# Rotating the keys of a hybrid decoder layer: the sine product and the sum on VectorE instead of GpSimd

## The chip, the cores and the metric

The kernel runs on the 8 cores of one Trainium2 chip. Each core has a TensorE (matmul, PE in the profile, PEld for its weight loads), a VectorE (DVE), a ScalarE (ACT), a GpSimd (POOL) and a SyncE (SP), which here only issues the DMAs. The metric is the device time of the slowest core, in microseconds. The cores don't talk to each other: each computes 64 of the 512 tokens, from all keys and values, which every core computes for itself.

## The reference, cut to what matters

One layer of a hybrid trunk: an RMSNorm, one projection to queries, keys and values of two groups of heads and a gate path z, attention in both groups, an output projection, a gated embedding and a last RMSNorm. Queries and keys are rotated first:

```python
def partial_rope(x, cos, sin):
    half = ROPE_DIM // 2
    x1, x2, rest = x[..., :half], x[..., half:ROPE_DIM], x[..., ROPE_DIM:]
    c, s = cos.astype(x.dtype), sin.astype(x.dtype)
    return jnp.concatenate([x1 * c - x2 * s, x2 * c + x1 * s, rest], axis=-1)
...
u = rmsnorm(h, g_mix[i])
proj = jnp.einsum('bsd,de->bse', u, w_in[i])
mq, mk, mv, dq, dk, dv, z = jnp.split(proj, offsets, axis=-1)
...
y = jnp.concatenate([m_out, d_out], axis=-1) * jax.nn.silu(z)
h = h + jnp.einsum('bse,ed->bsd', y, w_out[i])
pe = jnp.einsum('bsk,kd->bsd', p[i], w_ple[i])
gate = jax.nn.sigmoid(jnp.einsum('bsd,de->bse', rmsnorm(h, g_ple[i]), w_ple_gate[i]))
h = h + gate * pe
```

D_MODEL is 1024, SEQ 512, HEAD_DIM 64, ROPE_DIM 16; there are 8 heads of one group and 4 pairs of the other, so 1024 key columns. All data are float32.

## The kernel before, in words

**High and low halves.** Every float32 operand of TensorE is split: ScalarE copies it to a rounded form (the high half), VectorE subtracts that from the original (the low half), and a product is three matmuls (high with high, high with low, low with high). For the weights, SyncE loads tiles of 128x1024 into `raw`, four buffers; `weights_hi(j)` on ScalarE (L637) and `weights_lo(j)` on VectorE (L921) write the halves of tile j into a ring of nine. The load of tile j waits until the low half of tile j - 4 is done, so VectorE's place in its queue sets when a load starts.

**Key tiles.** The 1024 key columns are eight tiles of 128 columns (two heads each), u = 0 to 7, each with all 512 tokens as free dimension. TensorE writes tile u into a PSUM bank (`KBANK`: kb0, kb1, kb0, kb1, ow, ow, ou, ou; L299 for the first two, L319 to L321 in `keys`). `rope_start(u)` on VectorE shuffles partitions from that bank into `shuf` (L930) and multiplies the bank by the cosine table into `rot` (L931), which frees the bank (`k_read`). `rope_finish(u)` on GpSimd multiplies `shuf` by the sine table (L1305) and adds it to `rot` (L1306; `roped`). `k_round(u)` on ScalarE (L643) makes the high half, `k_rest(u)` on VectorE (L935) the low half. `rot` and `shuf` have two buffers each. In the trace both are called arena, the tensor in which they lie.

**Queries, scores, probabilities.** The core's own queries come in two groups, i = 0 and 1: `own_sum` (L940), four transposes on TensorE (`own_turn`, L377), `q_start` on VectorE (L947, L948), `q_finish` on GpSimd (L1310, L1311), the high half on ScalarE (L657, L658) and `q_rest` on VectorE (L955). For each key tile follow `score(u)` (L390 to L392), `maxima` (L982), `exponentials` (L677), `reciprocals` (L987), for the first four `map_scale` (L994), `normalise` (L682), `turn_probs` (L402) and the halves of the turned probabilities (`probs_round`, L688; `probs_rest`, L998). `values(n, kt)` (L336 to L338) computes values; the second value group uses kb0 and kb1 again, so it waits for the keys 2 and 3 to be read. `own_chunk` (L348, L349) computes queries and z, `z_start` (L964) and `z_gate` (L662) the gate's start.

**Order.** Each engine has its own queue, written out by hand as a list of calls, and the queues meet only at semaphores. Nothing is reordered at run time: a waiting instruction holds back all behind it on its engine.

Of the kernel before, what the change touches and what calls it, by code (L numbers as in the profile page):

```python
# [64 lines left out]
def used_count(kind, n, c=0):  # L65

    return USES.index((kind, n, c)) + 1


def build_program(nc, x_t, x_own, p_t, w_all, g_mix, g_ple, g_subln, g_final, lams, rope, mask_in, consts, out):  # L70
# [6 lines left out]
    with ctx:  # L77
        def sb(name, shape, dt=f32):
            return ctx.enter_context(nc.sbuf_tensor(name, shape, dt))

        def sem(name):
            return ctx.enter_context(nc.semaphore(name))
# [20 lines left out]
        rot = arena[:, 0:1024].rearrange("p (b c) -> p b c", b=2)  # L103
        shuf = arena[:, 1024:2048].rearrange("p (b c) -> p b c", b=2)
# [12 lines left out]
        rope_r = sb("rope_r", [P, 2, SEQ])  # L117
# [32 lines left out]
        def ps(name):  # L150
# [5 lines left out]
        KBANK = [kb0, kb1, kb0, kb1, ow, ow, ou, ou]  # L156
# [19 lines left out]
        u_hi, u_lo, x_sq, x_sum, x_ms, x_mean, x_rstd, x_wide, x_bc, rstd_done, tab_done = [  # L176
            sem(n) for n in "u_hi u_lo x_sq x_sum x_ms x_mean x_rstd x_wide x_bc rstd_done tab_done".split()]
        half_set, u_own, lam_prod, lam_sum, lam_exp, lam_done, gs_done, zeroed, pool_own = [
            sem(n) for n in "half_set u_own lam_prod lam_sum lam_exp lam_done gs_done zeroed pool_own".split()]

        k_read, roped, k_hi, k_lo = [sem(n) for n in "k_read roped k_hi k_lo".split()]

        own_copied, own_turned, own_summed, q_read, q_roped, q_hi, q_lo = [
            sem(n) for n in "own_copied own_turned own_summed q_read q_roped q_hi q_lo".split()]
# [94 lines left out]
        def _(pe_eng):  # L279
# [6 lines left out]
            def first_keys():  # L286

                for kt in range(KT):
                    piece = 1 + sum(kt >= b for _, b in W0)
                    pe_eng.wait_ge(w0_hi, piece)  # L290
                    pe_eng.wait_ge(u_hi, kt + 1)
                    for i, (w_part, u_part) in enumerate(((0, 0), (1, 0), (0, 1))):

                        if i == 1:
                            pe_eng.wait_ge(w0_lo, piece)
                        elif i == 2:
                            pe_eng.wait_ge(u_lo, kt + 1)
                        for u in range(2):
                            last = mm(KBANK[u][:, :], split_slot(u)[w_part][:, kt * P:(kt + 1) * P], usplit[:, kt, u_part, :],  # L299
                                      start=kt == 0 and i == 0, stop=kt == KT - 1 and i == 2)  # L300
                            if kt == KT - 1 and i == 2:
                                last.then_inc(tile_used, 1)
# [148 lines left out]
            def mix_out(n, c):  # L451

                j = tile_number("out", n, c)
                wait_tile(j)
                if c == 0:

                    pe_eng.wait_ge((own_summed, exps)[n], (4, NU)[n])
                for k in range(2):
                    u = 2 * c + k
                    pe_eng.wait_ge(y_lo, 1 + sum(u >= b for _, b in Y_GROUPS))  # L460
                    last = two_passes(OUTBANK[n], ysplit[:, u, :, :], j, k, u == 0, u == KT - 1)
                last.then_inc(tile_used, 1)
# [452 lines left out]
        def _(dve):  # L915
            V_ = nc.vector
# [6 lines left out]
            PAIRS = [*range(8, 16), *range(8), *range(16, 32)]  # L923

            def rope_start(u):

                dve.wait_ge(tile_used, used_count("k", u))
                if u >= 2:
                    dve.wait_ge(k_lo, u - 1)
                V_.stream_shuffle(shuf[:, u % 2, :], KBANK[u][:, :], PAIRS)  # L930
                V_.tensor_tensor(rot[:, u % 2, :], KBANK[u][:, :], rope_r[:, 0, :], ALU.mult).then_inc(k_read, 1)  # L931

            def k_rest(u):
                dve.wait_ge(k_hi, u + 1)
                V_.tensor_tensor(ksplit[:, u % 2, 1, :], rot[:, u % 2, :], ksplit[:, u % 2, 0, :].bitcast(f32), ALU.subtract).then_inc(k_lo, 1)  # L935
# [207 lines left out]
            lambda_sums()  # L1143
            weights_lo(6)
            rope_start(0)
            rope_start(1)
            weights_lo(7)
            weights_lo(8)
# [9 lines left out]
            q_start(0)  # L1158
            k_rest(0)
            rope_start(2)  # L1160
            q_rest(0)
            weights_lo(13)
# [126 lines left out]
        @block.gpsimd  # L1289
        def _(pool):  # L1290
            G = nc.gpsimd
            own = [0]

            def link(ins):

                own[0] += 1
                ins.then_inc(pool_own, 1)
                pool.wait_ge(pool_own, own[0])

            def rope_finish(u):  # L1300

                if u == 0:
                    pool.wait_ge(tab_done, 1)
                pool.wait_ge(k_read, u + 1)
                link(G.tensor_tensor(shuf[:, u % 2, :], shuf[:, u % 2, :], rope_r[:, 1, :], ALU.mult))  # L1305
                G.tensor_tensor(rot[:, u % 2, :], rot[:, u % 2, :], shuf[:, u % 2, :], ALU.add).then_inc(roped, 1)  # L1306

            def q_finish(i):
                pool.wait_ge(q_read, i + 1)
                link(G.tensor_tensor(own_s[:, :, :], own_s[:, :, :], rope_r[:, 1, 0:OWN].unsqueeze(1).broadcast_to([P, CU, OWN]), ALU.mult))  # L1310
                G.tensor_tensor(own_r[:, :, :], own_r[:, :, :], own_s[:, :, :], ALU.add).then_inc(q_roped, 1)  # L1311

            def token_pow():

                pool.wait_ge(x_mean, 1)
                G.tensor_tensor(rms4[:, :], rms4[:, :], mhalf[:, :], ALU.pow).then_inc(x_rstd, 1)  # L1316

            def head_pow():
                pool.wait_ge(o_mean, 1)
                G.tensor_tensor(orms[:, :], orms[:, :], mhalf[:, 0:2], ALU.pow).then_inc(o_rstd, 1)  # L1320

            def h_half_rstd():

                pool.wait_ge(h_sq, 2)
                link(G.tensor_tensor(ssa[:, :], ssq[:, 0:1], ssq[:, 1:2], ALU.add))  # L1325
                for i in range(2, HP):
                    pool.wait_ge(h_sq, i + 1)
                    link(G.tensor_tensor(ssa[:, :], ssa[:, :], ssq[:, i:i + 1], ALU.add))
                link(G.tensor_scalar(ssa[:, :], ssa[:, :], 1.0 / D_MODEL, EPS, ALU.mult, ALU.add))
                link(G.tensor_tensor(ssa[:, :], ssa[:, :], mhalf[0:OWN, 0:1], ALU.pow))  # L1330
                G.tensor_scalar(hrs[:, :], ssa[:, :], 0.5, 1.0, ALU.mult, ALU.mult).then_inc(h_rstd, 1)

            def gain_lower():

                pool.wait_ge(g_add, 1)
                G.tensor_tensor(hg[:, 0:COLS], h[:, 0:COLS], gfin[:, 0:COLS], ALU.mult).then_inc(f_gain, 1)

            def result_rstd():
                pool.wait_ge(f_sq, 1)
                link(G.tensor_scalar(fsa[:, :], fsq[:, 0:1], 1.0 / D_MODEL, EPS, ALU.mult, ALU.add))  # L1340
                for i in (1, 2):
                    pool.wait_ge(f_sq, i + 1)
                    link(G.tensor_scalar(fsa[:, :], fsq[:, i:i + 1], 1.0 / D_MODEL, fsa[:, 0:1], ALU.mult, ALU.add))
                G.tensor_tensor(frs[:, :], fsa[:, :], mhalf[0:OWN, 0:1], ALU.pow).then_inc(f_rstd, 1)

            G.memset(mhalf[:, :], -0.5).then_inc(half_set, 1)

            G.memset(qblk[:, 0:2, :, :].bitcast(f32), 0.0).then_inc(zeroed, 1)
            G.memset(qblk[:, 2:NU, :, :].bitcast(f32), 0.0).then_inc(zeroed, 1)

            token_pow()
            rope_finish(0)
            q_finish(0)
            for i in range(1, 5):
                rope_finish(i)
            q_finish(1)
            head_pow()
            for i in range(5, 8):
                rope_finish(i)
            h_half_rstd()  # L1360
            gain_lower()
            result_rstd()
# [61 lines left out]
```

## Time and profile before

| | |
|---|---|
| three timed runs | 172.94, 187.0, 172.99 us; median 172.99 |
| span of the profiled execution, page | 170.2 us, spans of the cores 168.8 to 170.3 us |
| median of the runs less the longest span | 2.7 us |
| busy: TensorE, VectorE, ScalarE, GpSimd | 151.2, 137.0, 102.8, 42.4 us |
| chain that ended last: TensorE, VectorE, DMA, GpSimd | 49, 24, 6, 5% |

The time of the profiled execution itself is not listed apart from its spans; the three runs give the time around them. A busy share is an average over stages in which different engines are the limit.

### The profile page before, as it was taken

The numbers are of one execution on the slowest core, as the hardware profiler recorded it, in microseconds if no ns is written. First come the engines' busy times: TensorE is split into PE (matmuls) and PEld (weight loads), VectorE is DVE, ScalarE is ACT, GpSimd is POOL, SyncE is SP. The second block draws the span as 40 slices with busy tenths as digits, with TensorE's granted clock in tenths as the row PEclk, the third lists the DMA queues.
The fourth block names the chain that finished last, engine by engine and source line by source line (L and its number), as shares of the span: only waits on it lengthen the run. The fifth ranks groups of instructions, "written<-read, shape, count | busy, mean of one in ns | idle before, by whom it ended". The sixth has DMA issues, their size and how long they took to land.

```text
span 170.2 us, 2111 instructions; the slowest of 8 cores (168.8 to 170.3 us)
## 1 busy us (share of the span) xinstructions
PE 151.2 (89%) x709; PEld 121.2 (71%) x709; DVE 137.0 (80%) x215; ACT 102.8 (60%) x168; POOL 42.4 (25%) x40
## 2 busy tenths in 40 slices
PE   6499999999999968999999899979999999879800
PEld 5276788888878745888888688858787888557800
DVE  1276796499997999895899698599999999998651
ACT  4375890840994326757783476395559696548551
POOL 4000000208006928000008413635080000003460
PEclk9999999999999997899999999999999999999985
DMA  2899795247679051748749437553746984540002
GB/s 86 217 324 342 199 317 177 116 140 189 227 213 287 15 194 60 239 135 246 232 145 289 189 114 260 143 203 137 228 151 213 269 264 163 209 123 0 0 0 62
DMA packets 10889, 30.28 MB, mean 178 GB/s; under 512 B 1792, under 2 KB 3072, under 8 KB 10880
## 3 DMA queue, kind: packets, MB, share of 16 engines
q1 hardware_dynamic: 10880, 30.16, 56.3%
q8 instruction: 5, 0.08, 0.2%
q14 instruction: 4, 0.03, 0.1%
HBM read 29.89 MB, written 0.26 MB: 177 GB/s over the span
## 4 chain that ended last, share of the span: by engine, by line
PE 49%; DVE 24%; DMA 6%; POOL 5%; ACT 5%; issue 4%; SPq 4%; POOLq 0%; ACTq 0%; DVEq 0%
DVE ring L921 7%; DMA raw<-in_w_all 6%; PE ow L348 4%; PE ow L349 4%; PE vb L336 3%; PE vb L337 3%; PE vb L338 3%; PE ow L319 2%; SPq L244 2%; PE ow L321 2%; PE ow L320 2%; DVE usplit L921 2%; DVE arena L930 2%; DVE vsplit L974 2%; PE tr L402 1%
## 5 line engine op out<-in xcount | busy, mean ns | idle before, releaser
L921 DVE TENSOR_TENSOR ring<-raw,ring 128x1024 fp32r<-128x1024 f32 x44 | 62.3, 1437 | 3.3 <-ACT ring L637 3.1
L637 ACT ACTIVATE ring<-raw 128x1024 fp32r<-128x1024 f32 x44 | 45.1, 1051 | 5.0 <-DMA raw<-in_w_all 5.0
L1305 POOL TENSOR_TENSOR arena<-arena,rope_r 128x512 f32<-128x512 f32 x8 | 12.7, 1591 | 47.0 <-DVE arena L931 47.0
L1306 POOL TENSOR_TENSOR arena<-arena 128x512 f32<-128x512 f32 x8 | 16.5, 2061 | 0.6
L348 PE MATMUL ow<-ring,uown 128*128 128x512 f32 x40 | 15.9, 397 | 0.8 <-DVE uown L1026 0.8
L349 PE MATMUL ow<-ring,uown 128*128 128x512 f32 x40 | 15.6, 390 | 0.0
L299 PE MATMUL kb<-usplit,ring 128*128 128x512 f32 x48 | 13.3, 440 | 2.6 <-ACT usplit L790 2.6
L299 PEld LDWEIGHTS kb<-usplit,ring 128*128 128x128 f32 x48 | 10.0, 216 | 6.2 <-issue 4.0
L336 PE MATMUL vb<-ring,usplit 128*128 128x512 f32 x32 | 13.6, 424 | 0.1
L338 PE MATMUL vb<-ring,usplit 128*128 128x512 f32 x32 | 12.8, 399 | 0.0
L337 PE MATMUL vb<-ring,usplit 128*128 128x512 f32 x32 | 12.7, 398 | 0.0
L677 ACT ACTIVATE arena<-sc,nmax 128x512 f32<-128x512 f32 x8 | 5.5, 683 | 8.1 <-DVE nmax L982 8.1
L348 PEld LDWEIGHTS ow<-ring,uown 128*128 128x128 f32 x40 | 7.5, 188 | 2.7 <-issue 1.2
L643 ACT ACTIVATE ksplit<-arena 128x512 fp32r<-128x512 f32 x8 | 5.0, 626 | 7.1 <-POOL arena L1306 7.0
L682 ACT ACTIVATE arena<-arena,rinv 128x512 f32<-128x512 f32 x8 | 5.8, 724 | 5.5 <-DVE rinv L994 3.8
L1132 DVE SCALAR_TENSOR_TENSOR usplit<-arena,gm,usplit 128x512 fp32r<-128x512 f32 x8 | 5.8, 749 | 4.1 <-ACT usplit L790 4.0
L349 PEld LDWEIGHTS ow<-ring,uown 128*128 128x128 f32 x40 | 7.5, 188 | 1.4
L1325 POOL TENSOR_TENSOR ssa<-ssq 64x1 f32<-64x1 f32 x1 | 1.2, 1225 | 28.2 <-ACT arena L701 28.2
L336 PE MATMUL kb<-ring,usplit 128*128 128x512 f32 x16 | 6.3, 397 | 2.0 <-DVE arena L931 2.0
L790 ACT ACTIVATE usplit<-arena,gm 128x512 fp32r<-128x512 f32 x8 | 5.5, 719 | 4.0 <-DMA gm<-in_g_mix 2.8
L1316 POOL TENSOR_TENSOR rms<-rms,mhalf 128x4 f32<-128x4 f32 x1 | 1.0, 1023 | 27.6 <-ACT rms L746 27.6
L1130 DVE TENSOR_TENSOR ring<-raw,ring 128x512 fp32r<-128x512 f32 (+2 forms) x4 | 2.8, 692 | 6.0 <-ACT ring L786 6.0
(217 smaller groups left out, 388.6 us busy)
## 6 DMA issues: line engine op xcount, KB each, us to landing
raw<-in_w_all SPq DMA_DIRECT2D x48, 512.0 KB, 4.3
arena<-in_x_t SPq DMA_DIRECT2D x8, 256.0 KB, 7.3
raw<-in_w_all SPq DMA_DIRECT2D x2, 256.0 KB, 6.1
rope_r<-in_rope SPq DMA_DIRECT2D x1, 512.0 KB, 9.2
raw<-in_w_all SPq DMA_DIRECT2D x1, 384.0 KB, 9.4
mask<-in_mask_in SPq DMA_DIRECT2D x1, 256.0 KB, 5.2
rope_r<-in_x_own SPq DMA_DIRECT2D x1, 256.0 KB, 6.5
arena<-in_g_final SPq DMA_DIRECT2D x1, 256.0 KB, 4.9
```

What stands on the lines that cost most here:

```text
L299: last = mm(KBANK[u][:, :], split_slot(u)[w_part][:, kt * P:(kt + 1) * P], usplit[:, kt, u_part, :], start=kt == 0 and i == 0, stop=kt == ...
L336: mm(VBANK[n][t][:, :], u_h, w_h, start=kt == 0, stop=False)
L337: mm(VBANK[n][t][:, :], u_h, w_l, start=False, stop=False)
L338: last = mm(VBANK[n][t][:, :], u_l, w_h, start=False, stop=kt == KT - 1)
L348: mm(o[:, :], left, w_h, start=first, stop=False)
L349: return mm(o[:, :], left, w_l, start=False, stop=end)
L637: A(split_slot(j)[0], raw[:, j % RAW, :], ACT.Copy).then_inc(w_hi, 1)
L682: A(probs[:, u % 2, :], probs[:, u % 2, :], ACT.Copy, scale=rinv[:, u:u + 1]).then_inc(probs_ready, 1)
L921: V_.tensor_tensor(lo, raw[:, j % RAW, :], hi.bitcast(f32), ALU.subtract).then_inc(w_lo, 1)
L1132: V_.scalar_tensor_tensor(usplit[:, kt, 1, :], xt_raw[:, kt, :], gm[:, kt:kt + 1], usplit[:, kt, 0, :].bitcast(f32), ALU.mult, ALU.subtrac ...
L1305: link(G.tensor_tensor(shuf[:, u % 2, :], shuf[:, u % 2, :], rope_r[:, 1, :], ALU.mult))
L1306: G.tensor_tensor(rot[:, u % 2, :], rot[:, u % 2, :], shuf[:, u % 2, :], ALU.add).then_inc(roped, 1)
```

## The change

`rope_finish` is taken out of GpSimd's program, and its two instructions stand at the end of `rope_start` on VectorE, with the same operands. The shuffle now counts a semaphore (`shuffled`) for which the sine product waits, and the sum waits for the cosine product and the sine product (`k_read`, `sine_done`). The key's bank is freed at the same instruction as before. ScalarE, TensorE and SyncE have the same lists.

```diff
-                V_.stream_shuffle(shuf[:, u % 2, :], KBANK[u][:, :], PAIRS)
+                V_.stream_shuffle(shuf[:, u % 2, :], KBANK[u][:, :], PAIRS).then_inc(shuffled, 1)
                 V_.tensor_tensor(rot[:, u % 2, :], KBANK[u][:, :], rope_r[:, 0, :], ALU.mult).then_inc(k_read, 1)
+                dve.wait_ge(shuffled, u + 1)
+                V_.tensor_tensor(shuf[:, u % 2, :], shuf[:, u % 2, :], rope_r[:, 1, :], ALU.mult).then_inc(sine_done, 1)
+                dve.wait_ge(k_read, u + 1)
+                dve.wait_ge(sine_done, u + 1)
+                V_.tensor_tensor(rot[:, u % 2, :], rot[:, u % 2, :], shuf[:, u % 2, :], ALU.add).then_inc(roped, 1)
...
-            def rope_finish(u):
-
-                if u == 0:
-                    pool.wait_ge(tab_done, 1)
-                pool.wait_ge(k_read, u + 1)
-                link(G.tensor_tensor(shuf[:, u % 2, :], shuf[:, u % 2, :], rope_r[:, 1, :], ALU.mult))
-                G.tensor_tensor(rot[:, u % 2, :], rot[:, u % 2, :], shuf[:, u % 2, :], ALU.add).then_inc(roped, 1)
...
             token_pow()
-            rope_finish(0)
             q_finish(0)
-            for i in range(1, 5):
-                rope_finish(i)
             q_finish(1)
             head_pow()
-            for i in range(5, 8):
-                rope_finish(i)
             h_half_rstd()
```

VectorE, the first two keys and the weight tiles behind them (tiles 7 and 8 are the L921 pair), before:

```order
L921 TENSOR_TENSOR ring<-raw,ring 128x1024 [waits w_hi]
L930 STREAM_SHUFFLE arena<-kb0 128x512 [waits tile_used]
L931 TENSOR_TENSOR arena<-kb0,rope_r 128x512
L930 STREAM_SHUFFLE arena<-kb1 128x512 [waits tile_used]
L931 TENSOR_TENSOR arena<-kb1,rope_r 128x512
L921 TENSOR_TENSOR ring<-raw,ring 128x1024 [waits w_hi] x2
```

and in the changed kernel:

```order
L921 TENSOR_TENSOR ring<-raw,ring 128x1024 [waits w_hi]
L930 STREAM_SHUFFLE arena<-kb0 128x512 [waits tile_used]
L931 TENSOR_TENSOR arena<-kb0,rope_r 128x512
L933 TENSOR_TENSOR arena<-arena,rope_r 128x512 [waits shuffled]
L936 TENSOR_TENSOR arena<-arena 128x512 [waits sine_done,k_read]
L930 STREAM_SHUFFLE arena<-kb1 128x512 [waits tile_used]
L931 TENSOR_TENSOR arena<-kb1,rope_r 128x512
L933 TENSOR_TENSOR arena<-arena,rope_r 128x512 [waits shuffled]
L936 TENSOR_TENSOR arena<-arena 128x512 [waits sine_done,k_read]
L921 TENSOR_TENSOR ring<-raw,ring 128x1024 [waits w_hi] x2
```

Four instructions now stand ahead of the low halves of tiles 7 and 8. VectorE again, from key 6 (bank ou) to the maxima of unit 5, before:

```order
L931 TENSOR_TENSOR arena<-ou,rope_r 128x512
L935 TENSOR_TENSOR ksplit<-arena,ksplit 128x512 [waits k_hi]
L921 TENSOR_TENSOR ring<-raw,ring 128x1024 [waits w_hi]
L982 ISA sc,nmax<-sc,mask 128x512 [waits scores]
```

and in the changed kernel, where L935 has become L940 and L982 L987:

```order
L933 TENSOR_TENSOR arena<-arena,rope_r 128x512 [waits shuffled]
L936 TENSOR_TENSOR arena<-arena 128x512 [waits sine_done,k_read]
L940 TENSOR_TENSOR ksplit<-arena,ksplit 128x512 [waits k_hi]
L921 TENSOR_TENSOR ring<-raw,ring 128x1024 [waits w_hi]
L987 ISA sc,nmax<-sc,mask 128x512 [waits scores]
```

The low half of key 5, for which the scores of unit 5 wait, has the sine product and the sum of key 6 ahead of it.

## Rows read from the trace of the kernel before

**Rows 1.** Page: busy time by engine, and the costliest group.
```profile
PE 151.2 (89%) x709; PEld 121.2 (71%) x709; DVE 137.0 (80%) x215; ACT 102.8 (60%) x168; POOL 42.4 (25%) x40
...
L921 DVE TENSOR_TENSOR ring<-raw,ring 128x1024 fp32r<-128x1024 f32 x44 | 62.3, 1437 | 3.3 <-ACT ring L637 3.1
```
**Rows 2.** Spans and granted clock of three cores.
```profile
core 1: 170.3 us, clock 0.981
core 2: 169.9 us, clock 0.983
...
core 5: 170.3 us, clock 0.971
```
**Rows 3.** Core 5 by stretches: length, busy time by engine, clock, DMA.
```profile
66.00:86.00 20.00, 20.00 (x94) 16.65 (x93) 17.17 (x29) 15.05 (x23) 2.47 (x2) 0.94 0.63 190
...
131.00:147.00 16.00, 15.47 (x89) 12.20 (x87) 15.42 (x31) 11.28 (x20) 0.00 (x0) 1.00 0.88 231
```
**Rows 4.** The line L921, core 5: duration ns, min/median/max.
```profile
L921 DVE TENSOR_TENSOR ring<-raw,ring x44: 1206/1220/2316, 17.7 to 157.1; 128x1024 fp32r<-128x1024 f32 x44
```
**Rows 5.** Timeline of VectorE, core 5, 38 to 70 us: start, us.
```profile
38.62 0.75 DVE L930 STREAM_SHUFFLE arena<-kb 128x512 f32<-128x512 f32 x1
39.25 0.67 DVE L931 TENSOR_TENSOR arena<-kb,rope_r 128x512 f32<-128x512 f32 x1
39.84 3.60 DVE L921 TENSOR_TENSOR ring<-raw,ring 128x1024 fp32r<-128x1024 f32 x2
...
55.73 2.07 DVE L955 SCALAR_TENSOR_TENSOR qblk<-own_r,qblk 64x256 fp32r<-64x256 f32 x2
57.83 4.43 DVE L921 TENSOR_TENSOR ring<-raw,ring 128x1024 fp32r<-128x1024 f32 x2
...
65.33 0.94 DVE L994 TENSOR_TENSOR rinv<-rinv,signs 128x1 f32<-128x1 f32 x1
66.20 3.43 DVE L921 TENSOR_TENSOR ring<-raw,ring 128x1024 fp32r<-128x1024 f32 x2
```
**Rows 6.** Timeline of GpSimd, core 5, key 3.
```profile
64.99 1.27 POOL L1305 TENSOR_TENSOR arena<-arena,rope_r 128x512 f32<-128x512 f32 x1 [3.81 <-DVE arena L931]
66.34 2.21 POOL L1306 TENSOR_TENSOR arena<-arena 128x512 f32<-128x512 f32 x1
```
**Rows 7.** Timeline of VectorE, core 5, 20 to 36 us.
```profile
20.85 4.68 DVE L1077 TENSOR_TENSOR xsum<-xsum,arena 128x512 f32<-128x512 f32 x6
...
34.33 1.29 DVE L1104 TENSOR_TENSOR rope_r<-rope_r,arena 128x512 f32<-128x512 f32 x2 [0.64 <-ACT arena L750]
```
**Rows 8.** Chain that ended last, core 5, 40 to 66 us.
```profile
43.48 4.38 DMA raw<-in_w_all
...
52.05 0.45 DVE own_s L947 x2
...
65.71 0.43 PE kb L337
```
**Rows 9.** Timeline of TensorE, core 5: idle time ahead in brackets.
```profile
64.96 0.75 PE L336 MATMUL kb<-ring,usplit 128*128 128x512 f32 x1 [2.02 <-DVE arena L931]
...
68.35 0.53 PE L336 MATMUL vb<-ring,usplit 128*128 128x512 f32 x1
...
114.07 0.50 PE L390 MATMUL sc<-ksplit,qblk 128*128 128x512 f32 x1 [1.11 <-DVE ksplit L935]
```
**Rows 10.** Timeline of TensorE, core 1.
```profile
67.26 0.66 PE L402 MATMUL tr<-cst,arena 128*128 128x128 f32 x4 [0.48 <-ACT arena L682]
...
94.04 0.43 PE L377 MATMUL tr<-cst,xsum 64*128 64x64 f32 x4 [0.57 <-DVE ptsplit L998]
```
**Rows 11.** Timeline of VectorE, core 5, keys 5 and 7.
```profile
103.71 0.74 DVE L930 STREAM_SHUFFLE arena<-ow 128x512 f32<-128x512 f32 x1
...
125.03 3.84 DVE L921 TENSOR_TENSOR ring<-raw,ring 128x1024 fp32r<-128x1024 f32 x2
```
**Rows 12.** Timeline of ScalarE, core 5, 109 to 130 us.
```profile
109.56 0.63 ACT L643 ACTIVATE ksplit<-arena 128x512 fp32r<-128x512 f32 x1 [3.86 <-POOL arena L1306]
...
128.98 0.68 ACT L677 ACTIVATE arena<-sc,nmax 128x512 f32<-128x512 f32 x1
```

More of the change, by code:

```diff
@@ L179, in build_program @@
             sem(n) for n in "half_set u_own lam_prod lam_sum lam_exp lam_done gs_done zeroed pool_own".split()]
-        k_read, roped, k_hi, k_lo = [sem(n) for n in "k_read roped k_hi k_lo".split()]
+        shuffled, k_read, sine_done, roped, k_hi, k_lo = [sem(n) for n in "shuffled k_read sine_done roped k_hi k_lo".split()]
         own_copied, own_turned, own_summed, q_read, q_roped, q_hi, q_lo = [
```

## Prediction, on record before the changed kernel ran

> **What bounds the kernel now.** I read the page first [rows 1]: TensorE is busy for 89% of the span and VectorE for 80%, so neither share alone tells what a longer VectorE queue costs. The spans of the cores come next [rows 2]: the slowest cores are 1 and 5, at 170.3 us, so a gain must reach both. The spans are 2.7 us below the median of the runs (172.99 us), and I carry that difference over. Then the windows [rows 3]: from 66 to 86 us TensorE is busy without a break, from 131 to 147 us VectorE is (15.42 of 16 us; the 19 us ahead of them are as full). So one microsecond costs different things in different places, and I walk from wait to wait. The start of the span, up to the first rotation at 37 us, is the same in both kernels, and so is the end behind 147 us, apart from the shift that reaches it.
>
> **What VectorE loses beside GpSimd today.** Alone, a low-half subtraction (L921, 128x1024, both inputs in SBUF) takes 1.22 us, the median; the longest took 2.316 and the mean is 1.437 [rows 1, 4]. The reader should see why in [rows 5, 6]: the tiny product L994 began at 65.33 and ended at 66.27, just when GpSimd's sine product ended (64.99 + 1.27 = 66.26); then L921 went first, GpSimd's sum waited for it (2.21 us), and the second L921 waited for that. The two engines take turns, and each waits for the whole instruction of the other. Sum of what this takes from VectorE: 44 x (1.437 - 1.220) = 9.5 us on L921, 2.07 - 0.85 = 1.2 us on the pair of L955 at 55.73 us (its twin of the second query group, without GpSimd beside it, took 0.85), and 0.94 - 0.15 = 0.8 us on L994 (0.15 is what its three sisters took): **11.5 us removed**, but only where GpSimd happened to work beside a two-input instruction.
>
> The Trainium skill, "SBUF — State Buffer", section "Who interferes with whom", says the same: a VectorE instruction with two SBUF inputs and a GpSimd instruction that reads SBUF exclude each other, and the one that issues second is fully blocked. By that rule each of the 16 moved instructions (1.3 us unblocked) could have cost VectorE up to its own length, 21 us; the trace shows 11.5, since the others met PSUM reads or idle time.
>
> **What is added.** Two 128x512 instructions per key tile, eight times. From the start of the shuffle to the cosine product is 0.63 us, from there to the next start 0.60 (38.62, 39.25, 39.84) [rows 5]. The sine product waits for the shuffle, which ends under the cosine product, so it comes at that pace. The sum waits for the sine product on its own engine. The nearest row is the chain of square sums, where each addition waits for the one before: 6 in 4.68 us with 0.693 for the last, so (4.68 - 0.69)/5 = 0.80 from start to start, against (1.29 - 0.69) = 0.60 for the unchained pair L1104 [rows 7]. I take 0.80 + 0.60 = **1.40 us per key, 11.2 us in all** (bounds 1.2 and 1.6 per key: no price for the wait, or one for both new instructions). So the sum on VectorE is nothing, -0.3 us. What is left is where the two fall.
>
> The Trainium skill, "VectorE: DVE Perf Modes", section "The DRAIN you can't avoid", measured that semaphores between chained instructions cost nothing extra. By it a key would cost 1.20 us and the forecast below would be about 0.6 us lower; the rows show 0.80 against 0.60, and I go by them.
>
> GpSimd keeps the query rotation and the small statistics; what it loses costs nothing there, since it only waited. The TensorE, ScalarE and SyncE queues are unchanged. The new waits of VectorE hold back whatever stands behind them, above all L921, which also frees the raw buffers for SyncE's weight loads.
>
> **Place 1, keys 0 and 1 (37 to 54 us): a loss.** Both rotations stand ahead of the subtractions of tiles 7 and 8. These began at 39.84 and took 3.60 as a pair, blocked once; now they begin 2.80 later and take 2.36, so tile 8 ends 1.56 later. The load it releases is on the chain of waits today: 43.48, 4.38 us, ScalarE 47.88, down to the shuffle of the queries at 52.05 [rows 8]. Tile 7 is 2.6 us later, its load too. I follow the ScalarE order: its copies and the first value evacuations come 1.6 us later, and so does the query shuffle: 53.7 for 52.05. TensorE had 0.5 us to spare there, so it turns the queries 1.1 us later. The bounds are 0, if tile 12 lands sooner, and 2.8, the whole of the two pairs.
>
> **Place 2, keys 1 to 3 (54 to 68 us): the gain.** Key 1 is ready long before it is asked for. VectorE: shuffle of key 2 at 55.4, four instructions 2.63, L955 0.85, to 58.9; the pair of L921, blocked today for 4.43 [rows 5], takes 2.36; maxima at 61.1 for 62.18; the shuffle of key 3 at 62.55 for 63.60; the bank is free at 63.9 where TensorE got it at 64.96 after 2.02 us idle [rows 9]. TensorE itself reaches that point at 63.9, so this idle time goes. But the first probabilities also wait for VectorE (L994): 63.18 + 0.60 + 0.80 + 0.60 + 0.51 = 65.7, and its end at 65.85 is only 0.4 earlier than 66.27, since the two new instructions of key 3 stand ahead of it. TensorE waited for exactly that on core 1 (0.48 at 67.26) [rows 10]. Gain on such a core: **0.5 us**. On core 5 the granted clock fell after the idle time (first matmul 0.75 us, where the one at 114.07 took 0.50, and the next at 0.43 apart) [rows 8, 9]; without the fall it gains 0.9 more, **1.4 us**. From there to 97 us TensorE is the bound and keeps the gain.
>
> **Place 3, key 4 (88 to 94 us): small loss.** 1.40 added, 1.08 of blocking gone (the pair at 89.83 was blocked once, as the one at 66.20), so the low half of the probabilities is 0.3 later. Core 1 waits for it already, 0.57 us [rows 10]: 0.3 us lost there, less on core 5.
>
> **Place 4, keys 5 to 7 (103.7 to 131 us): a loss.** Key 5: ScalarE waits 3.86 us today for GpSimd's sum, and the exponentials behind it start at 110.10 [rows 12]. That stall goes, but what is late next is VectorE's own maximum: 103.71 + 0.63 + 0.60 + 0.80 + 0.60 + 2.3 = 108.6 [rows 11], 0.3 behind today's, so the exponentials start at 109.4, only 0.7 earlier. Then L921 1.14, the shuffle of key 6 at 111.4, plus 1.40, and only then the low half of key 5: -0.7 + 1.4 = 0.7 later than today. TensorE waits for it today (1.11 us idle, 114.07) [rows 9] and gets it at 114.8. The blocking that goes behind it (1.1 and 0.5 us on the next two L921) helps only VectorE, which then waits for TensorE at the maxima of unit 6, 0.7 late. Key 7: +1.40 ahead of z's half product and three L921 (3.84 for the first two [rows 11], 2.36 unblocked): +1.40 - 1.48 on VectorE, but ScalarE's two weight copies behind z's tanh come 2.1 later and push the exponentials of unit 6 from 128.98 to 130.0 [rows 12]. From there VectorE is the bound up to 147 us. **Loss 0.9 us.**
>
> **Sum.** Core 1: -0.5 + 0.3 + 0.9 = +0.7. Core 5: -1.4 + 0.1 + 0.9 = -0.4. Core 2 (169.9 us), where the query turn already waited for VectorE, gains nothing at place 2: +1.2. The slowest core goes from 170.3 to about 171.1: **173.8 us**, 0.5% slower, which a measurement of this kernel can't tell from no change (it tells about 2%).
>
> **Rivals.** (1) **The clock falls at place 4.** TensorE's idle time ahead of the scores of unit 5 grows from 1.11 to 1.8 us. After 2.02 to 2.05 us the clock fell on three cores of eight, after 1.11 on none. If it falls, the next matmuls run at 1.2 GHz on the path: on core 5 the stretch from 64.96 to 68.35 took 3.39 us [rows 9], and 1.85 at the pace ahead of it, so +1.5 to 1.7: **175.5 us**, slower. It decides from about 2 us of idle time on; against it speaks that five of eight cores kept the clock even then. Chance 0.2. (2) **The loads absorb place 1**: if the weights of tiles 11 and 12 land sooner than today's 4.4 us or the order of ScalarE hides them, the query shuffle isn't later, and place 2 gives 2.1 us instead of 0.5: core 1 -0.9, **172.1 us**. For it: tile 11 isn't waited for today; against: tile 12 is. Chance 0.2. (3) **Nothing moves**: 11.5 removed and 11.2 added cancel, and losses are made up by the slack at the maxima, **173.0 us**. Chance 0.1. The forecast has 0.5, own range 173.0 to 174.6.
>
> **Range and chances.** The bounds of the chained wait (1.2 to 1.6 per key, three or four keys on the path) are worth 0.7 us either way. Below it reaches past rival 2 to 171.7, above past rival 1 to 175.8. Faster by over 2% (under 169.5) would need the whole of every wait back: 0.03. Slower by over 2% (above 176.5), rival 1 together with the upper bound or with a second fall: 0.05. Within 2%: 0.92.
>
> **What the profile after would show.** The longest L921 near 1.25 us and its mean near 1.22; L930 to L931, then the new product 0.60 behind it, the sum 0.80 behind that; ScalarE without a wait for a rotated key. The query shuffle near 53.7 us, no idle time of TensorE near 63 us, but one of about 1.3 us ahead of the first turned probabilities; idle time of 1.8 us near 114 us. The forecast is wrong if loads land at another pace at place 1, if the sum starts less than 0.7 us behind the product, or if the granted clock falls in another place than today.

## The result, and the profile after

The changed kernel took 176.30 us (median of 8 runs, 174.62 to 183.51), the kernel before 173.74 us beside it (8 runs): ratio **1.0143, interval 1.0106 to 1.0179**. It is slower, by 1.4% where 0.5% was forecast, and 176.30 us lies above the range (171.7 to 175.8). In microseconds the miss of 2.5 has two parts: the kernel before itself came to 173.74 instead of the 172.99 that I started from (0.75), and the change cost 2.56 instead of 0.8 (1.75). In some runs the cores of one die show a lower granted clock and take longer; ratios leave such runs out, and in the second of the comparisons below all runs were of that kind, so it has only medians.

The traced execution of the changed kernel took 174.62 us, the shortest of the eight: it is 1.7 us below their median, and what follows explains that execution and not the whole of the median.

First the cores, after: span and mean granted clock (1.000 is 2.4 GHz all the way).

```profile
core 1: 171.3 us, clock 0.984
core 2: 171.6 us, clock 0.973
...
core 4: 172.8 us, clock 0.973
core 5: 171.5 us, clock 0.970
```

Cores 1 and 5 were the slowest before, at 170.3 us [rows 2], and are 1.0 and 1.2 us longer. But the slowest core is now another one, core 4, 2.5 us above the slowest of before. So one part of the loss meets every core, and another only some. The page (of core 4), with the group of L921:

```profile
PE 151.7 (88%) x709; PEld 120.7 (70%) x709; DVE 135.6 (78%) x231; ACT 102.9 (60%) x168; POOL 13.2 (8%) x24
...
L921 DVE TENSOR_TENSOR ring<-raw,ring 128x1024 fp32r<-128x1024 f32 x44 | 52.7, 1218 | 4.3 <-ACT ring L637 4.1
```

The mean of L921 fell from 1437 to 1218 ns [rows 1], and its longest from 2316 to 1227 ns [rows 4]: VectorE never waits for GpSimd any more, and with 16 instructions more it is busy for 1.4 us less.

```profile
L921 DVE TENSOR_TENSOR ring<-raw,ring x44: 1204/1218/1227, 20.1 to 159.6; 128x1024 fp32r<-128x1024 f32 x44
```

The Trainium skill, "SBUF — State Buffer", section "Who interferes with whom", has this as an exclusive lock between a two-input VectorE instruction and a GpSimd instruction that reads SBUF; with and without GpSimd's 16 instructions, the two traces agree: 9.6 us less on L921 alone (44 x (1.437 - 1.218)).

VectorE on core 4, first key, then the tiles behind the second: each start to the next is the price of one instruction.

```profile
37.75 0.73 DVE L930 STREAM_SHUFFLE arena<-kb 128x512 f32<-128x512 f32 x1
38.38 0.67 DVE L931 TENSOR_TENSOR arena<-kb,rope_r 128x512 f32<-128x512 f32 x1
38.97 0.68 DVE L933 TENSOR_TENSOR arena<-arena,rope_r 128x512 f32<-128x512 f32 x1
39.75 0.69 DVE L936 TENSOR_TENSOR arena<-arena 128x512 f32<-128x512 f32 x1
40.37 0.73 DVE L930 STREAM_SHUFFLE arena<-kb 128x512 f32<-128x512 f32 x1
...
42.98 2.35 DVE L921 TENSOR_TENSOR ring<-raw,ring 128x1024 fp32r<-128x1024 f32 x2
```

From shuffle to shuffle a key takes 2.62 us, before it was 1.23 (38.71 less 37.48 on core 1): 1.39 per key, 1.40 was predicted.

Now the path, cut at four instants that both traces have. Means over the eight cores, in us, and the slowest core of each:

| stretch | before | after | difference | core 1 before, core 4 after |
|---|---|---|---|---|
| start to the shuffle of key 0 | 36.91 | 37.18 | +0.27 | +0.27 |
| to the query shuffle | 14.84 | 16.74 | +1.90 | +1.41 |
| to the shuffle of key 5 | 51.22 | 49.32 | -1.90 | -1.85 |
| to the maxima of unit 6 | 18.34 | 19.63 | **+1.29** | **+2.23** |
| to the last two subtractions for y | 24.79 | 25.27 | +0.48 | +0.47 |
| to the end | 23.56 | 23.52 | -0.04 | -0.03 |

In the mean of the cores, the loss at the queries and the gain behind it cancel up to key 5. The stretch from key 5 to the maxima of unit 6 is where the time goes, and it is not the same on all cores: before 18.32 to 18.37 us on every one, now 19.02 to 19.06 on five and 20.6 on cores 2, 4 and 6. TensorE on core 4 shows both parts. These are the scores of unit 5, with the idle time ahead in brackets:

```profile
112.07 0.60 PE L402 MATMUL tr<-cst,arena 128*128 128x128 f32 x4
114.47 0.50 PE L390 MATMUL sc<-ksplit,qblk 128*128 128x512 f32 x1 [1.81 <-DVE ksplit L940]
...
115.50 0.43 PE L320 MATMUL ou<-usplit,ring 128*128 128x512 f32 x1
115.73 0.63 PE L321 MATMUL ou<-usplit,ring 128*128 128x512 f32 x1
...
118.29 0.63 PE L321 MATMUL ou<-usplit,ring 128*128 128x512 f32 x1
118.72 0.59 PE L319 MATMUL ou<-usplit,ring 128*128 128x512 f32 x1
119.14 0.39 PE L320 MATMUL ou<-usplit,ring 128*128 128x512 f32 x1
```

The idle time is 1.81 us (1.80 to 1.82 on all eight cores; 1.8 was predicted) for the 1.11 of before [rows 9]: that is the 0.7 of every core. From 115.73 to 119.14 eight matmuls start 0.43 us apart where they start 0.23 apart ahead of it and behind: 8 x 0.20 = 1.6 us. The granted clock says the same: it is at 2.4 GHz ahead of the idle time and in the first matmuls behind it, and at 1.2 GHz in these eight. Windows of TensorE (start and end, length, busy time, number of instructions, clock, DMA) of core 1, which kept the clock, then core 2, then core 4:

```profile
116.00:120.00 4.00, 4.00 (x19) 1.00 0.68 147
...
112.00:116.00 4.00, 2.76 (x9) 0.83 0.52 145
116.00:120.00 4.00, 4.00 (x15) 0.74 0.64 224
...
112.00:116.00 4.00, 2.19 (x11) 0.96 0.60 158
116.00:120.00 4.00, 4.00 (x12) 0.61 0.88 187
```

Before, all eight cores had 1.00 in both windows. VectorE feels it at the maxima of unit 6, where it now sits idle:

```profile
113.12 0.69 DVE L936 TENSOR_TENSOR arena<-arena 128x512 f32<-128x512 f32 x1
113.73 0.69 DVE L940 TENSOR_TENSOR ksplit<-arena,ksplit 128x512 fp32r<-128x512 f32 x1
...
119.62 1.22 DVE L921 TENSOR_TENSOR ring<-raw,ring 128x1024 fp32r<-128x1024 f32 x1
124.02 0.70 DVE L987 CUSTOM_DVE_ANT_0 sc<-sc,mask 128x512 f32<-128x512 f32 x1 [3.18 <-PE sc L392]
```

The sum of key 6 (L936) stands directly ahead of the low half of key 5 (L940), and later VectorE sits idle for 3.18 us, waiting for TensorE. On core 0, which kept the clock, it is 1.62 us: the fall is the difference.

### The profile page after: what moved, and what is told of

It reads as the page before. It is cut to its first block, busy times and chain, and to the rows that moved or that the text cites. A ratio compares the mean times of both kernels' runs of the same rounds, so it can differ in the third digit from the quotient of the medians.

```text
span 172.8 us, 2118 instructions; the slowest of 8 cores (171.0 to 172.8 us)
## 1 busy us (share of the span) xinstructions
PE 151.7 (88%) x709; PEld 120.7 (70%) x709; DVE 135.6 (78%) x231; ACT 102.9 (60%) x168; POOL 13.2 (8%) x24
## 4 chain that ended last, share of the span: by engine, by line
PE 33%; DVE 32%; DMA 12%; ACT 8%; issue 6%; SPq 4%; POOL 2%; POOLq 0%; DVEq 0%; ACTq 0%
DMA raw<-in_w_all 12%; DVE ring L921 10%; DVE arena L930 3%; SPq L244 3%; PE vb L336 2%; DVE arena L933 2%; DVE arena L931 2%; DVE arena L936 2%; PE vb L338 2%; PE vb L337 2%; ACT ring L637 2%; DVE ptsplit L1003 2%; PE ow L348 2%; PE ou L321 1%; PE ou L319 1%
## 5 line engine op out<-in xcount | busy, mean ns | idle before, releaser
L921 DVE TENSOR_TENSOR ring<-raw,ring 128x1024 fp32r<-128x1024 f32 x44 | 52.7, 1218 | 4.3 <-ACT ring L637 4.1
L336 PE MATMUL vb<-ring,usplit 128*128 128x512 f32 x32 | 13.2, 414 | 0.3 <-DVE ring L921 0.3
L338 PE MATMUL vb<-ring,usplit 128*128 128x512 f32 x32 | 12.5, 391 | 0.0
L337 PE MATMUL vb<-ring,usplit 128*128 128x512 f32 x32 | 12.5, 391 | 0.0
L987 DVE CUSTOM_DVE_ANT_0 sc<-sc,mask 128x512 f32<-128x512 f32 x8 | 5.6, 694 | 3.2 <-PE sc L392 3.2
L336 PEld LDWEIGHTS vb<-ring,usplit 128*128 128x128 f32 x32 | 6.0, 188 | 1.8 <-DVE ring L921 0.8
L319 PE MATMUL ow<-usplit,ring 128*128 128x512 f32 x16 | 6.6, 414 | 0.6 <-DVE xsum L945 0.6
L338 PEld LDWEIGHTS vb<-ring,usplit 128*128 128x128 f32 x32 | 6.0, 188 | 1.4
L321 PE MATMUL ou<-usplit,ring 128*128 128x512 f32 x16 | 6.9, 434 | 0.0
L319 PE MATMUL ou<-usplit,ring 128*128 128x512 f32 x16 | 6.9, 432 | 0.0
```

Source lines behind the costliest of these rows:

```text
L319: mm(o[:, :], w_h, usplit[:, kt, 0, :], start=kt == 0, stop=False)
L321: last = mm(o[:, :], w_l, usplit[:, kt, 0, :], start=False, stop=kt == KT - 1)
L336: mm(VBANK[n][t][:, :], u_h, w_h, start=kt == 0, stop=False)
L337: mm(VBANK[n][t][:, :], u_h, w_l, start=False, stop=False)
L338: last = mm(VBANK[n][t][:, :], u_l, w_h, start=False, stop=kt == KT - 1)
L921: V_.tensor_tensor(lo, raw[:, j % RAW, :], hi.bitcast(f32), ALU.subtract).then_inc(w_lo, 1)
```

## The experiments

Three theories. **A**: key 6's sine product and sum stand ahead of key 5's low half; TensorE waits 0.7 us longer, and by that idle time its clock falls on some cores. **B**: keys 0 and 1 hold back the tiles behind them and so the weight loads. **C**: it is VectorE's total load, wherever the instructions stand. The kernel before takes 173.7 to 178.0 us by chip and time, so kernels are compared only within one comparison, where the kernel before ran beside them on the same chip. The diffs are cut to the calls that move: `rope_sum(u)` stands for the change's two instructions with their waits, and the engines that wait for a key wait for whichever engine finishes it.

**First comparison, four kernels** (before: 176.94 us, 33 runs).

Keys 5 to 7 back on GpSimd, the others on VectorE:

```diff
-                rope_sum(u)
+                if u not in (5, 6, 7):
+                    rope_sum(u)
...
+            for i in range(5, 8):
+                rope_finish(i)      # GpSimd
```

> Keys 0 to 4 are finished by VectorE as in the changed kernel, keys 5 to 7 by GpSimd as before. Theory A (the loss is made at place 4: the sum of key 6 ahead of the low half of key 5, TensorE's longer wait, the clock that falls after it): the 1.8 us of idle time before the scores of unit 5 is back at 1.1, no clock falls there, ratio to before 1.000 to 1.003. Theory B (the loss is made at place 1, where the loads of tiles 11 and 12 leave later): the loss stays, 1.010 to 1.014. Theory C (VectorE simply has more to do, wherever it stands): five eighths of 1.4%, 1.009.

Measured: 175.91 us, ratio 0.9957 (0.9902 to 1.0012). With the last three keys back on GpSimd nothing is lost, though the query shuffle is as late as in the changed kernel (16.74 us behind the first key shuffle, mean of the cores). That is against B (1.010 to 1.014) and against C (1.009). A had expected 1.000 to 1.003; the interval doesn't tell whether the first five keys help. The idle time ahead of the scores of unit 5 is 0.37 to 0.66 us in this trace, where 1.1 was expected, at a granted clock of 0.81 on every core, and no clock fell to 1.2 GHz there.

The opposite cut, keys 0 to 4 back on GpSimd:

```diff
-                rope_sum(u)
+                if u > 4:
+                    rope_sum(u)
```

> The mirror of it: keys 0 to 4 are finished by GpSimd as before, keys 5 to 7 by VectorE. Theory A: nearly the whole loss of the changed kernel, idle time of 1.8 us before the scores of unit 5 and the clock fallen on some cores, ratio 1.010 to 1.016. Theory B: 1.000 to 1.004. Theory C: three eighths of 1.4%, 1.005.

Measured: 178.56 us, ratio 1.0093 (1.0064 to 1.0122). Keys 5 to 7 alone cost 0.9%, a little under A's 1.010. The clock fell at place 4 on one core of the trace (core 5, behind 1.63 us of idle time). The two cuts tell the change apart: the loss is in the last three keys, against B, and about as large as that of the whole change (1.4% in the first measurement, 1.0% in the third comparison below).

All keys on VectorE, but the low half of key 5 taken ahead of key 6's sine product and sum (`rope_sum`, the change's two instructions with their waits):

```diff
             rope_start(6)       # shuffle and cosine product only
             k_rest(5)
+            rope_sum(6)
```

> The changed kernel with one move: for key 6 the low half of key 5 stands ahead of the sine product and the sum of key 6, instead of behind them. All sixteen instructions stay on VectorE. Theory A: TensorE gets the scores of unit 5 1.4 us sooner (idle time 0.4 instead of 1.8), no clock falls, ratio 0.996 to 1.002. Theory B and Theory C: as the changed kernel, 1.012 to 1.016, since neither the loads of place 1 nor VectorE's work changes.

Measured: 176.46 us, ratio 0.9924 (0.9866 to 0.9981). With one pair of instructions moved by one place, the kernel with all keys on VectorE is faster than before. VectorE has the same instructions in all, so C falls. The scores of unit 5 on core 5 start with no idle time ahead (0.4 us was expected; the clock is at 0.81 here, so TensorE itself comes later):

```profile
112.97 0.70 PE L405 MATMUL tr<-cst,arena 128*128 128x128 f32 x4
113.49 0.55 PE L393 MATMUL sc<-ksplit,qblk 128*128 128x512 f32 x1
```

The wait left as it is, but TensorE's idle time filled with seven matmuls whose result is overwritten:

```diff
             turn_probs(4)
+            pe_eng.wait_ge(exps, 5)
+            for _ in range(7):
+                mm(sc[:, :], usplit[:, 0, 0, 0:P], usplit[:, 0, 0, :], start=True, stop=True)
             score(5)
```

> The changed kernel with seven additional matmuls (results thrown away, about 1.6 us) that TensorE runs in the idle time before the scores of unit 5. The wait of the path stays, only the idle time of TensorE goes. If the fallen clock is the larger part of the loss (Theory A): no core below full clock from 112 to 120 us, ratio 1.005 to 1.008. If the clock is not the cause: 1.014 as the changed kernel, or more if the matmuls run past the wait.

Measured: 177.98 us, ratio 1.0054 (1.0016 to 1.0093). The ratio is in the expected range. The clock is not as expected: no core fell to 1.2 GHz, but from 112 to 120 us all stood at 0.81 to 0.94 and not at full clock. The unfilled kernel did not run in this comparison; both ran side by side in the third.

**Second comparison, four kernels** (before: 178.00 us, 9 runs; medians only, which I use as a ranking). Cores 0 to 3 kept a mean granted clock of 0.95 to 0.97 here, where cores 4 to 7 had 0.91 to 0.92, and show the same picture alone. The median of their four spans, median of all runs, in us:

| before | changed | tiles first | both moves | all late |
|---|---|---|---|---|
| 171.4 | 172.2 | 172.3 | 169.5 | 167.6 |

The changed kernel again, as the partner of the next three:

> The changed kernel itself, beside the versions that follow. On the first chip its ratio to before was 1.014; on the chip of the first four experiments the parts of it gave 0.996 and 1.009, so I expect 1.007 to 1.014 here.

Measured: 178.49 us, 1.003 of before. Its profile shows the fall at place 4 once more, on cores 2 and 3. TensorE on core 3:

```profile
115.41 0.60 PE L390 MATMUL sc<-ksplit,qblk 128*128 128x512 f32 x1 [1.59 <-DVE ksplit L940]
115.80 0.63 PE L391 MATMUL sc<-ksplit,qblk 128*128 128x512 f32 x1
```

Tiles 7 and 8 ahead of the sums of keys 0 and 1:

```diff
             rope_start(0)
             rope_start(1)
             weights_lo(7)
             weights_lo(8)
+            rope_sum(0)
+            rope_sum(1)
```

> The changed kernel, with the sine products and sums of keys 0 and 1 behind the low halves of tiles 7 and 8 instead of ahead of them, so that the loads of tiles 11 and 12 leave as early as they can. Theory A (place 4 makes the loss, place 1 costs little): the query shuffle comes 1 to 2 us sooner after the first key shuffle (15 us instead of 16 to 17), but only 0.5 us or less reach the end, ratio 0.997 to 1.000 times that of the changed kernel. Theory B (place 1): the whole loss goes, 0.986 times that of the changed kernel or less.

Measured: 178.13 us, 0.998 of the changed kernel. Place 1 was mended (the query shuffle follows key 0 by 15.86 us, mean of the cores, for 16.76), and little of it arrived: from key 0 to key 5 it is 65.91 for 66.22. The loss at place 1 is real but is mostly taken up on the way. That refutes B. At place 4 the idle time is as in the changed kernel, and the clock fell behind it on cores 2, 5 and 6.

This edit together with the one at key 6 (`rope_sum(6)` behind `k_rest(5)`):

> Both moves together: tiles 7 and 8 ahead of the sums of keys 0 and 1, and the low half of key 5 ahead of the sum of key 6. Theory A: at or a little below the version with the second move alone (0.992 on the earlier chip), 0.985 to 0.992. Theory B: as the tiles-first version.

Measured: 175.76 us, 0.985 of the changed kernel. From the shuffle of key 5 to the maxima of unit 6 it takes 18.20 us for 20.01.

In addition the sums of keys 3, 4 and 7 behind whatever is waited for:

```diff
             map_scale(0)
+            rope_sum(3)
...
             probs_rest(3)
+            rope_sum(4)
...
             own_sum(3)
+            rope_sum(7)
```

> Both moves, and the sums of keys 3, 4 and 7 each behind the instructions that another engine waits for: key 3 behind the scale of the first probabilities, key 4 behind the low half of the turned probabilities of unit 3, key 7 behind z's half product and the sum of z's two halves. If order alone decides (Theory A): the waits of TensorE for the first probabilities (1.1 us) and for the low half before the second query turn go, ratio 0.975 to 0.988. If VectorE's load decides (Theory C): as the changed kernel.

Measured: 174.88 us, 0.980 of the changed kernel and 0.982 of before: the fastest of all. From key 0 to key 5 it takes 63.99 us where the kernel with both moves takes 65.94. VectorE on core 3 shows the order, L948 (the low half of key 5) ahead of L941 and L944 (key 6), and TensorE what is left of the wait:

```profile
110.92 0.67 DVE L934 TENSOR_TENSOR arena<-ou,rope_r 128x512 f32<-128x512 f32 x1
111.51 0.68 DVE L948 TENSOR_TENSOR ksplit<-arena,ksplit 128x512 fp32r<-128x512 f32 x1
112.11 0.68 DVE L941 TENSOR_TENSOR arena<-arena,rope_r 128x512 f32<-128x512 f32 x1
112.89 0.69 DVE L944 TENSOR_TENSOR arena<-arena 128x512 f32<-128x512 f32 x1
```

```profile
112.24 0.50 PE L393 MATMUL sc<-ksplit,qblk 128*128 128x512 f32 x1 [0.40 <-DVE ksplit L948]
```

**Third comparison, four kernels** (before: 175.23 us, 21 runs), to price the clock apart from the wait.

The changed kernel:

> The changed kernel itself, as the neighbour of the next three on their chip: between 1.003 and 1.014, by the share of cores on which the clock falls at place 4.

Measured: 176.69 us, ratio 1.0102 (1.0072 to 1.0132).

The filled one:

> The seven additional matmuls in TensorE's idle time before the scores of unit 5 once more, now beside the changed kernel on the same chip. If the fall of the clock after that idle time is a large part of the loss: no core at half clock from 112 to 120 us and 0.5 to 1% less time than the changed kernel. If not: the same time.

Measured: 175.85 us, ratio 1.0035 (1.0000 to 1.0071). The scores wait for the same instruction in both; core 0 of the changed kernel, then of the filled one (L583 are the seven):

```profile
113.11 0.60 PE L402 MATMUL tr<-cst,arena 128*128 128x128 f32 x4
115.52 0.50 PE L390 MATMUL sc<-ksplit,qblk 128*128 128x512 f32 x1 [1.81 <-DVE ksplit L940]
```

```profile
113.17 0.60 PE L402 MATMUL tr<-cst,arena 128*128 128x128 f32 x4
113.52 1.87 PE L583 MATMUL sc<-usplit 128*128 128x512 f32 x7
115.58 0.50 PE L390 MATMUL sc<-ksplit,qblk 128*128 128x512 f32 x1 [0.19 <-DVE ksplit L943]
```

The scores start 2.41 us behind the turns in both, so the wait is whole, and yet 0.7% of the 1.0% is gone. The profiled execution of the changed kernel happened to keep its clock at this place (no core under 0.8, where a fall shows near 0.6), so its trace can't show the fall. That execution took 175.31 us, the shortest of the kernel's seven here, with the wait whole: close to the 175.23 of before. For the others there are only the clocks of each execution. Means over the eight cores of the executions that count in the ratios:

| kernel | executions | granted clock | span, us |
|---|---|---|---|
| before | 17 | 0.947 | 171.7 |
| changed | 6 | 0.953 | 173.2 |
| changed, filled | 8 | 0.960 | 172.4 |

Filling raises the clock by 0.007 of the whole span, 1.2 us of some 173, and shortens the span by 0.9 us. That kernel adds work and removes no wait, so the clock is the likely source of its gain. Between executions the changed kernel's clock varies from 0.940 to 0.964, the filled one's only from 0.958 to 0.963. But the mean clock holds more than place 4: one such fall takes 0.010 off the mean of its core (core 4 above lost 0.04 and 0.39 of two 4 us windows, 1.7 of 172.8 us), so 0.007 would be falls on seven cores of ten, more than any trace shows. Before's mean clock is the lowest, which place 4 doesn't explain either: the two kernels below, which have before's first keys, show 0.81 to 0.90 from 50 to 60 us in their traces on all cores, and the changed one 1.00 there.

Before, with two chained additional instructions (128x384, their result unused) on VectorE ahead of key 6's shuffle: the wait without the change.

```diff
+            two_more()
             rope_start(6)
```

> The kernel before with two additional chained instructions on VectorE (128x384, their result unused, about 1.1 us) at one place only: ahead of the shuffle of key 6. Theory A: this alone lengthens TensorE's wait before the scores of unit 5 from 1.1 to 2.2 us, the clock falls there, and the time grows by 1 to 2.5 us, 1.006 to 1.014. Theory C (the load of VectorE): 1.1 us in a queue that is full from there to 147 us, but no fall, 1.003 to 1.006.

Measured: 176.60 us, ratio 1.0086 (1.0057 to 1.0115). 1.07 us of VectorE at this one place make nearly the whole loss of the changed kernel, though with a longer wait than the changed kernel's 1.81 us. C's 1.006 is not outside the interval; the fall that the trace shows is what speaks against it. The idle time is 2.16 us on cores 0 to 3 and 1.57 to 2.02 on the others, and the clock fell after it on cores 0, 1 and 7; windows 112:116 and 116:120 of core 0, then of core 2:

```profile
112.00:116.00 4.00, 1.84 (x11) 1.00 0.41 131
116.00:120.00 4.00, 4.00 (x13) 0.60 0.33 109
```

```profile
112.00:116.00 4.00, 1.84 (x10) 1.00 0.40 134
116.00:120.00 4.00, 4.00 (x20) 1.00 0.29 86
```

From key 5 to the maxima of unit 6 core 0 took 21.03 us, core 2 19.41: the fall costs 1.6 us.

Before, with the low half of key 5 ahead of the whole of key 6:

```diff
-            rope_start(6)
             k_rest(5)
+            rope_start(6)
```

> The kernel before (all keys finished by GpSimd) with the one move of the order: the low half of key 5 ahead of the shuffle of key 6. It tells what of the gain of the reordered versions is the order alone. TensorE's wait of 1.1 us goes: 0.995 to 0.998. If it is as low as 0.987, the move of the work to VectorE gained nothing in the reordered versions.

Measured: 175.15 us, ratio 0.9965 (0.9935 to 0.9996). The order alone gives 0.35%, in another comparison than the 1.8% of the fastest version, so that isn't the order of key 5 and 6 alone. The kernel with the keys on VectorE and this order had 0.9924 (0.9866 to 0.9981); the two intervals overlap, so what the move of the work itself gains is not shown by this pair.

## Why the prediction was wrong

**What held.** The prices of instructions: 0.78 us from the sine product to the sum (0.80 predicted), 1.39 per key (1.40); 11.6 us of blocking gone (9.6 on L921, 1.2 on the halves of the queries, 0.8 on the tiny product; 11.5 predicted). ScalarE no longer waits for a rotated key. The idle time of 2.02 us near 63 us is gone, and 1.08 us stands ahead of the first turned probabilities (about 1.3 predicted). The scores of unit 5: 1.81 us idle (1.8), 0.7 later on every core. The Trainium skill, "VectorE: DVE Perf Modes", section "The DRAIN you can't avoid", measured a semaphore between chained instructions at nothing; here it is 0.78 behind a wait against 0.59 to 0.62 without one, as [rows 7] had said. Of the two new waits only the one for the instruction directly ahead has this price; the sine product, which waits for the shuffle one instruction further back, comes at 0.59.

**The step that failed** is the choice between the forecast and rival 1, the clock at place 4. "After 2.02 to 2.05 us the clock fell on three cores of eight, after 1.11 on none", and 1.8 us lay between, "it decides from about 2 us of idle time on": chance 0.2. It fell after 1.81 us on three cores of eight, and after 1.59 and 1.73 on cores 3 and 2 in the second comparison. The size was right (1.5 to 1.7 us predicted, 1.6 measured, 20.6 for 19.03), the weight was wrong, in two ways. A point set at the one instance of before was no threshold: the same 1.8 us left five cores alone. And the question was asked of one core, while the metric is the slowest of eight. If three in eight fall, the slowest is more likely one of them than not (1.6 us is more than the 1.1 us by which the spans of the five that kept the clock differ); "five of eight cores kept the clock" was no evidence for the kernel's time. The chance should have been above half. It is no certainty: in the trace core 7, which kept its clock, is the second slowest at 172.1 us, longer than cores 2 and 6, which lost it.

**The terms that were mis-sized.** The 2.7 us between the longest span and the time, carried over from before, is 1.8 in the traced execution (174.62 less 172.8). Place 1: the query shuffle came 1.9 us later in the mean (1.65 predicted), but 3.0 on core 1. Place 2 was to give core 1 a net 0.2 and core 5 1.3 up to key 5. They lost 0.6 and 0.2. Core 1 lost it at the queries; core 5, where the clock no longer falls, gained 1.9 us behind them, for the 2.9 that the prediction comes to. The mean of the eight cores is 0.00. Behind the maxima of unit 6 0.2 were predicted and 0.48 lost; with key 7's sum moved behind, the fastest version has 24.95 us there, nearly before's 24.79, but with key 7 back on GpSimd the first cut had 25.44 in another comparison (25.0 on its cores 4 to 7, whose clock was less disturbed there), so the cause of this 0.3 stays open.

**The rivals.** Rival 2 (loads absorb place 1) is refuted: the query shuffle is 1.9 us later, and in the kernel with the tiles first, where it came 0.9 us sooner, only 0.3 of it was left at key 5. Rival 3 is refuted by the interval. Rival 1 is what the trace shows: its slowest core fell and is 2.5 us longer than the slowest of before, which is the rival's 175.5 less 173.0. That the same 2.5 us on the 173.74 of before come to 176.3, the measured median, is in part luck, since the traced execution itself took only 174.62. In the four others that count, the slowest core took 173.8 to 175.1 us, and in two of them its mean clock was 0.951 or 0.952, where the fallen core of the trace has 0.973. So those cores lost more clock than one such fall; where, no trace shows.

**Still open**: what share of executions has the fall (the traces of the changed kernel show three cores of eight, two of eight and none); what lengthened the executions around the median beyond the traced one; and which of keys 3 and 4 gives the fastest version its 2 us up to key 5, since both were moved together. That the fill removes a fall and not something else rests on the times and the mean clocks, not on a pair of traces, so the division of the loss between the wait and the clock is argued; its place is shown.

## What to carry to other kernels

When a change moves instructions within an in-order queue, price the idle time that they open on the matmul engine twice: once as the wait, and once as the chance that the clock falls behind it, and take that chance for the slowest of all cores and not for one. Moving the work off GpSimd paid here only with the right order: two instructions that stood one place too early made it a loss, and behind what others wait for they left the fastest kernel of all. Put results that nobody waits for behind the first result that somebody does. Where the wait can't be moved, matmuls whose result is overwritten can fill it; here they took back 0.7 of 1.0%.

## What the runs showed of the hardware that was not expected

- Ahead of the scores of unit 5 the clock fell to 1.2 GHz behind 1.58 to 2.16 us of idle time in five traces (the changed kernel in two of its three, keys 0 to 4 on GpSimd, tiles first, two more at key 6), each time on one to three of eight cores, while others with as much idle time kept it. It cost 1.6 us where it could be measured (eight matmuls 0.43 for 0.23 us apart).
- Near 66 us, in the four traces with before's first keys, it fell on 13 of the 20 cores that had sat idle for 2.02 to 2.06 us, and on none of the 12 with 0.88 to 1.45 us. The change removes that idle time, and opens the one ahead of unit 5.
- In the three later comparisons the granted clock also sits at 0.81 for stretches of some 3 to 15 us, in the trace of every kernel, often on all cores of a die in the same microseconds (112 to 120 us on cores 4 to 7 of the changed kernel in the second, for one). The Trainium skill, "TensorE: Matmul & The Clock Gate", section "Seeing it yourself", tells of a limit on peak current that holds a whole die at 13/16 of the clock; 13/16 is 0.8125, and the rows agree with the level. They don't always agree on the whole die: in the same trace cores 2 and 3 are held for some 3 us from 112 us, and cores 0 and 1 are not. The same kernel before took 173.7 us where no trace had such a stretch, and 175.2 to 178.0 us where the kernels beside it did.
